# Two projection pieces in an attention unit, and the way from the last output product to the experts rearranged

### What does this kernel compute?

```python
h = rmsnorm_2(x, g_mix[l])
proj = h @ w_in[l]                                   # 31 pieces of 256 columns
q_d, k_d, v_d, q_s, k_s, v_s, gate_d, gate_s = split_cols(proj, IN_WIDTHS)
y_dil = dilated_attention(q_d, k_d, v_d)             # 3 groups of 8 heads, merged
y_swa = swa_sink_attention(q_s, k_s, v_s, sinks[l])  # 16 heads
mixed = (jax.nn.sigmoid(gate_d) * (y_dil @ w_br_dil[l])
         + jax.nn.sigmoid(gate_s) * (y_swa @ w_br_swa[l]))
x = x + mixed @ w_out[l]
x = x + hier_moe(rmsnorm_2(x, g_ffn[l]), ...)        # best of 4 groups, 2 of its 8 experts
```

```python
# hier_moe, 32 experts
g_top = jnp.argmax(g_logits, axis=-1)
e_w, e_idx = lax.top_k(jax.nn.softmax(e_logits_of_g_top, axis=-1), TOP_K)
for e in range(N_EXPERTS):
    a = jax.nn.silu(hf @ w_e_gate[e]) * (hf @ w_e_up[e])
    out = out + gates[:, e:e + 1] * (a @ w_e_down[e])
```

### What does the change do?

There are seven edits. `DURING` spreads the pieces, two to nearly every unit (three, three, three, one, one, one, two, none, two, two, two, two before; now two in ten units, one in two). ScalarE empties a unit's transposes first and makes `w_hi` for the next pieces behind that. The dilated output (`dT`) is transposed inside the last unit, the first half of the other (`sT0`, `sT1`) behind the first branch piece. The last output piece fills two banks, one for each tile of 128 tokens, and is added and squared by tiles. The `w_hi` of one piece moves behind the norm, and the table of Exp is asked for ahead of the router's result. Seven and four small VectorE operations of the router become two and one. The tables of the three extra slots move from before the gathering products into the first expert steps, and the first slot reads the gathered tokens in place, without the copy.

```diff
-DURING = [[1, 3, 5], [7, 9, 11], [13, 15, 17], [18], [19], [20], [21, 22], [], [23, 24], [25, 26], [27, 28],
+DURING = [[1, 7], [3, 9], [5, 11], [13, 15], [17, 18], [19, 20], [21, 22], [23], [24, 25], [26, 27], [28],
           [29, 30]]
...
+    + [(2, "w3_0"), (5, "w3_1")]
...
                 prob_transposes(l, u, len(units[u]), Sb2)
+                if u == 11:
+                    wait_emptied(pe, l, "o0_1")
+                    transposes(l, [f"dT{g}" for g in range(2)], yd)
                 between()
...
-                else:
-                    wait_emptied(pe, l, "o0_1")
-                    transposes(l, [f"dT{g}" for g in range(2)], yd)
-                    wait_emptied(pe, l, "o1_1")
-            transposes(l, [f"sT{g}" for g in range(2)], ys)
...
                 if i == 0:
+                    wait_emptied(pe, l, "o1_1")
+                    transposes(l, ["sT0", "sT1"], ys)
+                else:
                     pe.wait_ge(once("y_ready"), 1)
                     transposes(l, ["sT2", "sT3"], ys, first=2)
...
-            for i in range(4):
+            for i in range(3):
                 rows_piece(l, P_OUT2 + i, f"w{i}", after=None if i else 10)
+            w = weights(split_no(l, P_OUT2 + 3), (P_OUT2 + 3) % SLOTS)
+            for t in range(TT):
+                out = wait_empty(pe, l, f"w3_{t}")
+                for k in range(KC):
+                    ins = three(out[:, 0:CW], (xT_hi[:, k, t * P:(t + 1) * P], xT_lo[:, k, t * P:(t + 1) * P]),
+                                (w[0][:, k * CW:(k + 1) * CW], w[1][:, k * CW:(k + 1) * CW]), k == 0, k == KC - 1)
+                if t == 0:
+                    ins.then_inc(once("out2_tile0_done"), 1)
+            ins.then_inc(released, 1)
...
-                pe.wait_ge(xs_ready, s + 1)
+                first = isinstance(s, int) and s == 0
+                if first:
+                    for n in range(2 * KC):
+                        wait_emptied(pe, l, f"xg{n}")
+                else:
+                    pe.wait_ge(xs_ready, s)
+                tokens = XG[:, :, 0:CAP] if first else xs[par]
...
                 soft(l, u, n, Sb2, u < 8)
-                for p in fills[:1]:
-                    ahead(l, PROJ_AT[p])
...
                 pT_evac(l, u, n, pT2)
+                for p in fills[:1]:
+                    ahead(l, PROJ_AT[p])
+                if u == 11:
+                    turned_r(["dT0", "dT1"], lambda g: aux_r[:, g * 512:(g + 1) * 512], 4)
                 for p in fills[1:]:
                     ahead(l, PROJ_AT[p])
...
+            sigmoids(sig_d, "z26")
             turned_hi(l, ["sT0", "sT1"], 6)
...
+            ahead(l, 31)
+            sigmoids(sig_s, "z30")
             turned_hi(l, ["sT2", "sT3"], 8)
...
-            for i in range(31, 37):
+            for i in range(32, 37):
                 ahead(l, i)
             turned_hi(l, [f"mT{g}" for g in range(4)], 10)
-            for i in range(37, 41):
+            for i in range(37, 40):
                 ahead(l, i)
...
-            norm(2 * LAYERS + 2, lambda h, t: wait_emptied(act, l, f"w{2 * h + 1}"))
+            norm(2 * LAYERS + 2, lambda h, t: wait_emptied(act, l, f"w3_{t}" if h else "w1"))
+            table(ACT.Exp)
...
             act.activation(nat_hi, nat[:, :, :], ACT.Copy).then_inc(once("nat_hi_ready"), 1)
+            ahead(l, 40)
...
-            slot_tokens(0, 0)
             act.wait_ge(once("bases_ready"), 1)
             step_(0, 0, first=True)
...
+                    if u == 11 and n == 0:
+                        dilated_lo()
...
-            el, prod = room(TT * EPG), room(TT * EPG)
-            for g in range(NG):
-                dst = el if g == 0 else prod
-                then(tt(dst, lg[:, :, NG + g * EPG:NG + (g + 1) * EPG],
-                        ghot[:, :, g:g + 1].broadcast_to([P, TT, EPG]), ALU.mult))
-                if g:
-                    then(tt(el, el, prod, ALU.add))
+            el, prod = room(TT * EPG), room(TT * NE)
+            p4 = prod.rearrange("p t (g e) -> p t g e", g=NG)
+            then(tt(p4, lg[:, :, NG:nr].rearrange("p t (g e) -> p t g e", g=NG), bc(ghot, 3, EPG), ALU.mult))
+            then(dve.tensor_reduce(el, prod.rearrange("p t (g e) -> p t e g", g=NG), AX, ALU.add))
...
             then(dve.tensor_copy(base_f[:, 0:NE], start_f))
-            then(dve.tensor_scalar(over_at, start_f, float(CAP), None, ALU.add))
-            then(dve.tensor_scalar(over, total, float(CAP), None, ALU.is_gt))
-            then(dve.tensor_tensor_scan(over_rank, ones_p[:, 0:NE], over, 0.0, ALU.mult, ALU.add))
-            for o in range(EXTRA):
+            dve.tensor_copy(base_ids[:, 0:NE], start_f).then_inc(once("bases_ready"), 1)
+            dve.wait_ge(once("bases_ready"), 1)
+            for n in range(1, 2 * KC, 2):
+                src = wait_filled(dve, l, f"xg{n}")
+                empty(l, f"xg{n}", dve.tensor_copy(XG[:, KC + n // 2, 0:TOP_K * SEQ], src[:, :]))
+                wait_emptied(dve, l, f"xg{n}")
...
+            def extra_start():
+                then(dve.tensor_scalar(over_at, start_f, float(CAP), None, ALU.add))
+                then(dve.tensor_scalar(over, total, float(CAP), None, ALU.is_gt))
+                then(dve.tensor_tensor_scan(over_rank, ones_p[:, 0:NE], over, 0.0, ALU.mult, ALU.add))
+
+            def extra_table(o):
                 then(dve.scalar_tensor_tensor(over_hot, over_rank, float(o + 1), over, ALU.is_equal, ALU.mult))
                 then(tt(picked, placed, bc(over_hot, 1, TT), ALU.mult))
...
                 lower_next(h, par, g)
+                if first:
+                    extra_start()
+                    extra_table(0)
                 lower_next(h, par, g + 1)
...
             step_(0, 0, first=True)
+            extra_table(1)
             step_(0, 1)
+            extra_table(2)
+            extra_end()
```

More of the change, by code:

```diff
@@ L159 @@
     + [(p % 2, f"bd{p}") for p in range(4)] + [(4 + p % 2, f"bs{p}") for p in range(4)]
-    + [(6 + g % 2, f"mT{g}") for g in range(4)] + [(4 + p % 2, f"w{p}") for p in range(4)]
+    + [(6 + g % 2, f"mT{g}") for g in range(4)] + [(4 + p % 2, f"w{p}") for p in range(3)]
+    + [(2, "w3_0"), (5, "w3_1")]
     + [(6 + g % 2, f"fT{g}") for g in range(4)] + [(6, "route"), (7, "count")]
@@ L983, in _ @@
                     if u + 1 == 4:
-                        wait_emptied(pe, l, "z17")
+                        wait_emptied(pe, l, "z11")
                     if u + 1 == 8:
@@ L989, in _ @@
                 prob_transposes(l, u, len(units[u]), Sb2)
+                if u == 11:
+                    wait_emptied(pe, l, "o0_1")
+                    transposes(l, [f"dT{g}" for g in range(2)], yd)
                 between()
+                if u == 4:
+                    wait_emptied(pe, l, "z17")
                 k = (0, 1, 2)[0 if u < 8 else (u - 8) // 2 + 1]
@@ L1072, in project @@
                         ws = slice(c * DE, (c + 1) * DE)
-                        ins = three(out[:, :], (xs[par][:, k, :], xs[par][:, KC + k, :]),
+                        ins = three(out[:, :], (tokens[:, k, :], tokens[:, KC + k, :]),
                                     (w[0][:, ws], w[1][:, ws]), k == 0, k == KC - 1)
@@ L1412, in _, with turned_r @@
                 ahead(l, i)
+            def turned_r(names, at, n0):
+                for g, name in enumerate(names):
+                    src = wait_filled(act, l, name)
+                    act.activation(at(g), src[:, :], ACT.Copy).then_inc(acts_hi, 1)
             for u in range(12):
@@ L1431, in _, with sigmoids @@
                 pT_evac(l, u, n, pT2)
+                for p in fills[:1]:
+                    ahead(l, PROJ_AT[p])
+                if u == 11:
+                    turned_r(["dT0", "dT1"], lambda g: aux_r[:, g * 512:(g + 1) * 512], 4)
                 for p in fills[1:]:
                     ahead(l, PROJ_AT[p])
[L1434 to L1440, removed]
+            def sigmoids(v, name):
+                wait_emptied(act, l, name)
+                for h in range(2):
+                    hs = slice(h * 512, h * 512 + 512)
+                    act.activation(v[:, :, hs], v[:, :, hs], ACT.Sigmoid).then_inc(once("sigmoid_ready"), 1)
+            sigmoids(sig_d, "z26")
             turned_hi(l, ["sT0", "sT1"], 6)
[L1442 to L1445, removed]
+            ahead(l, 31)
+            sigmoids(sig_s, "z30")
             turned_hi(l, ["sT2", "sT3"], 8)
[L1447 to L1450, removed]
-            for i in range(31, 37):
+            for i in range(32, 37):
                 ahead(l, i)
             turned_hi(l, [f"mT{g}" for g in range(4)], 10)
-            for i in range(37, 41):
+            for i in range(37, 40):
                 ahead(l, i)
@@ L1485, in slot_tokens @@
             def slot_tokens(s, par):
[L1487 to L1492, removed]
+                at = base_ids[0:1, s:s + 1] if isinstance(s, int) else base_ids[0:1, bass.ds(s, 1)]
```

(60 more changed lines are left out.)

### Where does the old version spend its time?

The page is one execution under the profiler, slowest core; times in us unless marked ns, Lnnn a source line. Parts: engine busy times, 40 slices in busy tenths (PEclk is TensorE's granted clock), DMA queues, the critical chain, the costliest instruction groups (busy, mean ns, idle before and its releaser), DMA issues.

```text
span 1919.2 us, 27710 instructions
## 1 busy us (share of the span) xinstructions
PE 1764.6 (92%) x10496; PEld 1564.6 (82%) x10496; DVE 1306.7 (68%) x1441; ACT 1045.4 (54%) x1078; POOL 0.2 (0%) x4
## 2 busy tenths in 40 slices
PE   7988899989898999799889887599999999999997
PEld 7977899979777999698878876488888888888885
DVE  5786444457865444654435455689999999999996
ACT  4254443443544343433323443288888888888885
POOL 0000000000000000000000000000000000000000
PEclk9988999989788999899979988599999999999998
DMA  7232454532322554343312322278888888888883
GB/s 268 89 132 71 150 192 176 187 118 91 131 87 92 193 197 177 136 180 111 132 45 89 110 110 83 83 299 338 333 338 329 339 333 338 330 331 333 337 334 153
DMA packets 53380, 378.81 MB, mean 197 GB/s; under 512 B 6048, under 2 KB 6336, under 8 KB 8000
## 3 DMA queue, kind: packets, MB, share of 16 engines
q1 hardware_dynamic: 52240, 374.78, 52.5%
q10 hardware_dynamic: 1072, 3.09, 0.5%
HBM read 376.79 MB, written 1.05 MB: 197 GB/s over the span
## 4 chain that ended last, share of the span: by engine, by line
PE 85%; DVE 8%; ACT 4%; issue 3%; DMA 0%; ACTq 0%; DVEq 0%
PE banks L589 23%; PE banks L590 23%; PE banks L591 23%; PE banks L1100 3%; PE banks L684 2%; PE banks L623 2%; PE banks L710 2%; DVE arena L1551 2%; PE banks L653 1%; PE banks L1118 1%; PE banks L696 1%; ACT w_hi L1156 1%; ACT arena L1248 1%; PE banks L866 1%; DVE w_lo L1551 1%
## 5 line engine op out<-in xcount | busy, mean ns | idle before, releaser
L1551 DVE TENSOR_TENSOR w_lo<-raw,w_hi 128x2048 fp32r<-128x2048 f32 x293 | 669.6, 2291 | 219.7 <-ACT w_hi L1156 182.2
L1156 ACT ACTIVATE w_hi<-raw 128x2048 fp32r<-128x2048 f32 x138 | 263.3, 1910 | 370.5 <-PE banks L591 345.6
L1483 ACT ACTIVATE w_hi<-raw 128x2048 fp32r<-128x2048 f32 x155 | 295.2, 1917 | 56.5 <-PE banks L591 54.9
L589 PE MATMUL banks<-w_hi,xT_hi 128*128 128x256 f32 (+2 forms) x912 | 304.7, 334 | 9.8 <-issue 6.8
L591 PE MATMUL banks<-w_lo,xT_hi 128*128 128x256 f32 (+2 forms) x912 | 300.4, 329 | 0.0
L590 PE MATMUL banks<-w_hi,xT_lo 128*128 128x256 f32 (+2 forms) x896 | 293.9, 328 | 0.0
L589 PE MATMUL banks<-xT_hi,w_hi 128*128 128x256 f32 x968 | 280.4, 290 | 0.5 <-DVE xT_lo L1551 0.5
L590 PE MATMUL banks<-xT_hi,w_lo 128*128 128x256 f32 x968 | 278.2, 287 | 0.0
L591 PE MATMUL banks<-xT_lo,w_hi 128*128 128x256 f32 x968 | 277.8, 287 | 0.0
L589 PEld LDWEIGHTS banks<-w_hi,xT_hi 128*128 128x128 f32 x912 | 178.4, 196 | 26.3 <-issue 9.1
L589 PE MATMUL banks<-w_hi,aux_r 128*128 128x512 f32 x472 | 185.8, 394 | 9.8 <-DVE aux_r L1756 4.7
(11 more groups left out here) (284 smaller groups left out, 2392.2 us busy)
## 6 DMA issues: line engine op xcount, KB each, us to landing
raw<-in_stream SPq DMA_DIRECT2D x301, 1024.0 KB, 4.8
xT<-in_stream SPq DMA_DIRECT2D x52, 1024.0 KB, 4.8
cc<-in_cc SPq DMA_DIRECT2D x1, 1185.0 KB, 13.7
lc<-in_lc ACTq DMA_DIRECT2D x2, 570.5 KB, 4.8
x<-in_x SPq DMA_DIRECT2D x1, 1024.0 KB, 4.9
out<-nat SPq DMA_DIRECT2D x1, 1024.0 KB, 4.0
lrow<-in_lrow ACTq DMA_DIRECT2D x2, 288.0 KB, 6.5
arena<-in_masks SPq DMA_DIRECT2D x1, 512.0 KB, 16.5
```

What stands on the lines that cost most here:

```text
L589: pe.matmul(out, stat[0], mov[0], start=first, stop=False)
L1156: act.activation(w_hi[:, s, :], raw[:, s, :], ACT.Copy).then_inc(hi_ready, 1)
L1483: act.activation(w_hi[:, j % SLOTS, :], src, ACT.Copy).then_inc(hi_ready, 1)
L1551: return dve.tensor_tensor(out, a_, b_, op)
```

### How fast was the old version?

| what | value |
|---|---|
| time, median of 3 runs | 1920.53 us (1920.33 to 1922.18) |
| the profiled execution | 1921.21 us, its span 1919.2 us, mean granted clock 0.939 |
| busy: TensorE, VectorE, ScalarE | 92%, 68%, 54% of the span |
| the chain that ended last | PE 85%, DVE 8%, ACT 4%, issue 3% |
| TensorE busy and granted clock, 1080 to 1100 us (attention, two pieces a unit) | 18.06 us of 20, 1.00 |
| the same, 1190 to 1230 us (norm, router, tables) | 18.16 us of 40, 0.50 |
| experts, 1242 to 1260 us: VectorE busy | 11.25 us of 18 |
| experts, 1700 to 1800 us: TensorE and VectorE busy | 100.00 and 91.50 us of 100 |

### Faster or slower?

The edit saved 2.7% of the run time.

| what | before | after |
|---|---|---|
| time, median | 1921.26 us (1920.33 to 1922.18, 4 runs) | 1869.69 us (1868.25 to 1870.07, 4 runs) |
| ratio, 95% interval | | 0.973 (0.9713 to 0.9747) |
| span of the profiled execution | 1919.2 us | 1868.3 us |
| mean granted clock | 0.939 | 0.953 |

What follows compares the result with a forecast made beforehand. TensorE was taken to set the pace or wait for one named engine before the experts, and to be busy without a gap behind. Savings 11 + 1 + 7 + 6 + 6 + 3 + 7 - 3 = 38 us gave 1882.5 us, range 1870 to 1898.

Steps and rivals of the forecast that it cites:

- the worth of that swap: Attention: emptying the transposes' bank before w_hi leaves about 0.6 us a unit of TensorE's 18.2 us waits; 11 us saved.
- The spread of the pieces: Attention: fewer one-piece units at clock 0.67, none without a piece, 7 us; a second piece hides remaining waits, 1 us.
- Branches and norm: Behind the attention: transposed-input waits end under other products, 6 us; the norm's 8.4 us wait shrinks, 6 us.
- The router: Router: eight fewer small operations and an Exp table loaded ahead take 3 us off the 11.6 us wait.
- The gathering: Ahead of the experts: VectorE's extra tables and the 2.8 us token copy go; less half-clock need, 7 us saved.
- As much again: Gathering: a further wait before the 4.6 us one, on the same banks and of like size, also goes.
- The first expert steps: First three expert steps: VectorE gets about 10 us of added small work against limited free time; 3 us lost.
- The slower time that I named: Attention and first expert steps: late w_hi starves TensorE 2 us a unit, stalls 10 us; 1928 us; slower chance 0.03.

### Why was the prediction right in direction and too small?

**The main cause of the 51.6 us** is one swap in ScalarE's program. In each attention unit it used to make the high part of a weight piece (1.91 us) before it emptied the PSUM bank that TensorE's third transpose needs; now it empties first. With this swap alone the kernel took 1891.84 us against 1919.8, 28.0 us less, and with it alone undone the changed kernel took 1897.95 us against 1868.96, 29.0 us more. Spreading the projection pieces gave 6.6 us alone and 7.9 us on top of the swap, and what changed behind the attention the remaining 14 to 16 us.

**The step that failed** is the worth of that swap. I gave it 11 us, as if 0.6 us a unit remained of the waits and nothing else hung on them. Two things were missing. First, ScalarE was free long before the first transposes ended (in one unit of the changed kernel it had been idle for 7.36 us), so it empties a bank under the next transposes, and at most 0.3 us a unit remains. With the swap alone the transposes' waits for ScalarE fell from 19.9 to 3.1 us, 16.8 us instead of 11; 1.7 us of that is a first unit that my rows, from 900 us on, had left out. Second, the waits brought the clock down. I put the half-clock stretches down to the missing projection pieces only. With the swap alone and the pieces where they were, the 274 matmuls of the three units with one projection piece each went from 56.8 us at a mean granted clock of 0.75 to 44.1 us at 0.88. Of these 12.7 us, 4.4 us are idle time and 8.3 us are busy time (49.67 to 41.37 us). Time at half clock over the attention, taken as twice one minus the mean clock, fell from 0.16 x 246.8 = 39 us to 0.08 x 219.1 = 18 us, and half of that difference, 11 us, is time saved. TensorE's busy time for the same matmuls of the attention says the same without the clock's record: 221.44 us before and 210.46 with the swap alone, 11.0 us less. 16.8 and 11 make 28.

The two terms account for the attention of all four kernels, each of the two parts (pieces spread, order swapped) left out or put in:

| kernel | attention us | waits for ScalarE | lost to half clock | the rest |
|---|---|---|---|---|
| before | 246.8 | 22.6 | 19.7 | 204.5 |
| pieces spread | 239.3 | 22.9 | 14.4 | 202.0 |
| order swapped | 219.1 | 5.8 | 8.8 | 204.5 |
| both | 211.7 | 4.7 | 4.2 | 202.8 |

The waits are those of transposes and values. "Lost to half clock" is one minus the mean clock times the length; the clock has two digits, so it is good to about 1 us. The rest is the same to 2.5 us.

TensorE's clock, told by rows: over the three one-piece units TensorE was busy 49.67 of 56.8 us with gaps of 1.7 us at the transposes and had a mean clock of 0.75, half of that stretch at 1.2 GHz; with the swap alone it was busy 41.37 of 44.1 us with gaps of at most 0.3 us there and had 0.88. The Trainium skill, page "TensorE: Matmul & The Clock Gate", section "A second HAM failure mode: psum-queue depth-cycling", tells of a kernel that idled briefly between groups while it went round its PSUM banks, and whose clock went back and forth between half and full. This trace agrees: two banks, a gap of 1.7 to 1.9 us a unit, and half-clock stretches that came and went.

**The spread of the pieces** was forecast at 7 us for the clock and 1 us for the values' waits, and measured at 6.6 us alone (1913.18 against 1919.8 us). Here the reason was right as well: the clock was low where units had one piece, and TensorE's busy time in the attention fell by 7.1 us (221.44 to 214.36). The values' waits fell by the 1.1 us forecast (2.7 to 1.6 us), and the transposes' rose from 19.9 to 21.3 us, as a unit that had no piece before got one.

**Branches and norm** were forecast at 6 and 6 us; the stage became 12.2 us shorter. The number is right in part by luck. TensorE's idle time in the stage fell by 8.4 us (18.6 to 10.2): the norm's wait gave the 6.0 us forecast (8.4 to 2.4 us), but of the 6.9 us of branch waits that went (4.1 and 2.8 us) a new wait of 4.2 us took most. The other 3.8 us are busy time (68.50 to 64.66 us), of which I had counted nothing: eight transposes, which took 1.6 us of TensorE's time here (1111.31 to 1112.90 us), moved into the attention, and the mean clock rose from 0.89 to 0.95. All this is read from the two traces, not tested by itself.

**The router** was forecast at 3 us and gave 5.4 us. The wait for VectorE's small operations fell by the 3.0 us forecast (11.6 to 8.6 us). The other 2.4 us are the router's 32 matmuls, 407 ns each before, at a clock of 0.50, and 279 ns in the median after. I had counted no clock there, and it isn't certain: of four profiles with the same code from the norm to there, three had 279 ns and one (with the tables of the extra slots made early) 407 ns.

**The gathering** was forecast at 7 us and gave 7.4 us up to the first expert product, again not all for the reason given. The wait of 4.6 us went, and the wait ahead of the first expert fell from 2.8 to 1.2 us. "As much again" as the 4.6 us, which I had counted on the same banks, did not go: the 4.7 us ahead of the first gathering product were 4.7 us after the change too. The remaining 1.1 us are busy time of the same products, 11.55 us at a mean clock of 0.67 before and 10.44 us at 0.74 after.

**The first expert steps** were forecast to lose 3 us and lost 6.8 us. I set VectorE's 10 us of added work against its free time of the whole steps. But the third step has no such free time at the point where the work was put, and TensorE waits for what comes behind it in VectorE's program, 2.9 us at one place. With the tables of the extra slots made before the gathering again, and nothing else changed, 6.4 of the 6.8 us came back (677.1 us from the first expert product to the end, 676.7 us before the change) and 7.2 us were lost ahead of the experts: moving the tables is worth about 0.8 us, where I had counted 7 us gained by tables and token copy together and 3 us lost to the tables. That the two lengths agree to 0.4 us is a sum of two differences: up to the first slot's transposes of its hidden values that kernel took 12.3 us against 13.8 us before the change, at a clock of 1.00 against 0.88, and 1.9 us more from there to the end. What the 1.9 us are is open.

**The slower time that I named**, 1928 us, by late high parts that starve TensorE in every unit and by stalls in the first expert steps, does not follow from its own terms: 2 us in each of 12 units and 10 us are 34 us, and with most of the 38 us lost as well that would be over 1935 us. The starving did not occur.

The misses partly cancel: +14.7 us in the attention, +2.4 in the router, +0.4 in the gathering, +0.2 in branches and norm, -3.8 in the experts and -1.0 ahead of the attention make the 12.9 us by which the spans' difference of 50.9 exceeds 38.

### What carries over to other kernels?

Where TensorE waits for a bank to be emptied, look at what the emptying engine does just before: a long preparation that nobody needs soon, put ahead of a short copy that somebody waits for, costs nearly its full length in every round (waits of 1.7 to 1.9 us here for a preparation of 1.91 us), and swapping the two cost nothing here. Price such a wait with the clock: if the stage's granted clock is below 1.00 and the gaps recur, removing the gaps may give back the half-speed time too, here 11 us beside 17. And free time of an engine over a whole step does not pay for work put at one point of it: ask which result comes next behind the added work, and who waits for it.

### What did the runs show of the hardware that was not expected?

In these runs the clock of a stretch went with short gaps and with the amount of matmul work together. Gaps of 1.7 us at the transposes did not lower it where units had two pieces (1.00 from 900 to 1000 us with the pieces spread and the gaps left in). Three one-piece units with the same gaps had a mean clock of 0.75, and the same 274 matmuls with gaps of at most 0.3 us at the transposes had 0.88.

The router's matmuls show how much of a small product follows the clock: 128 columns loaded and 36 streamed took 407 ns at a clock of 0.50 and 279 ns in the median of the profile after the change. Which of the two they get is not settled by the code alone: of four profiles with the same code from the norm to that point, three had 279 ns and one 407 ns; the four profiles with the old code there all had 407 ns.
